# All tiles pass layer 0 before any passes layer 1, with layer 1's weights cast in DRAM

### What is the reference?

```python
def trunk_layer(x, c, s0, lb, ...):             # two layers, weights shared by prompt and sample
    shift, scale, gate = split(silu(c) @ w_ada + b_ada)
    h = rms_norm(x, norm_g) * (1 + scale) + shift
    u, v, z_a, q, f, i, z_b, g_a, g_b = split(h @ w_in)          # 1024 -> 9 x 1024
    y_a = gelu(u) * (tril(w_s) @ layer_norm(gelu(v)) + b_s) * silu(z_a)   # in chunks of 128
    o, s_new = hgrn2_recurrence(silu(q), k, i, log_f, s0)        # 8 heads, state 128 x 128
    y_b = rms_norm_head(o) * silu(z_b)
    m = sigmoid(g_a) * (y_a @ w_pa) + sigmoid(g_b) * (y_b @ w_pb)
    return x + gate * (m @ w_o), s_new, v
# per core: 2 prompt sequences of 2048 (zero state), 4 sample streams of 64 (given state);
# after layer 1 a final rms_norm; states of both groups and the sample's v are outputs too
```

### What does the change do?

Units now run through layer 0 for tiles 0, 1, 2, 3, 8, 4, 5, 6, 7, and then through layer 1 in the same order, so the sample stands between the two sequences. x of a prompt tile is stored to DRAM after layer 0 and loaded again before layer 1, through the same two buffers; the sample's x has a buffer of its own. Layer 0's weights are cast and kept as before. Layer 1's are not cast on the way into the buffers at all: its 24 blocks are copied with a cast from DRAM to DRAM, eight in each of units 5, 6 and 7, on GpSimd's queue, and are loaded from the scratch in every unit. Layer 1's six w_ada blocks move from units 1 and 2 to units 2 and 3. The DMA transposes begin at unit 4.

```diff
+LAYER = [0, 1, 2, 3, 8, 4, 5, 6, 7]
+UNITS = [(t, l) for l in range(2) for t in LAYER]
...
-ADA = {0: {11: (0, 4), 13: (0, 5)}, 1: {6: (1, 0), 9: (1, 1), 11: (1, 2), 13: (1, 3)}, 2: {11: (1, 4), 13: (1, 5)}}
+ADA = {0: {11: (0, 4), 13: (0, 5)}, 2: {6: (1, 0), 9: (1, 1)}, 3: {6: (1, 2), 9: (1, 3), 11: (1, 4), 13: (1, 5)}}
...
-    return b >= B_ADA or use_of(u) <= kept_at(b)
+    return b >= B_ADA or UNITS[u][1] == 0 and use_of(u) <= kept_at(b)
...
+def copied_at(u):
+
+    return range(8 * (u - 5), 8 * (u - 4)) if 5 <= u < 8 else range(0)
...
 def by_dma(u):
 
-    return u >= 8
+    return u >= 4
...
+    xsc = nc.dram_tensor("xsc", [NPT, 128, 8, 512], F32).ap()
...
+        in_wsc.update({(1, b): (d_l1, 16 * 24) for b in range(B_ADA)})
...
                 if q["p"] and q["first"]:
                     if q["seq"]:
-                        e.wait_ge(d_sp[l], 16)
+                        e.wait_ge(d_so, 64 * (l + 1))
                     e.memset(S[:, l], 0.0).then_inc(t_S0.sem, 1)
...
                 casts(u, 13)
+                for b in copied_at(u):
+                    e.dma_start(out=wsc[1, b], in_=wall[1, b]).then_inc(d_l1, 16)
...
+                    if u and i == (6 if early else 11 if q["p"] else 14):
+                        if early:
+                            e.wait_ge(t_xu.sem, t_xu.at(u, 0))
                         else:
-                            e.dma_start(out=xT[nx % 2][:, :, 0:256], in_=xs_d[:, :, :]).then_inc(d_x[nx % 2], 16)
+                            e.wait_ge(t_fy.sem, t_fy.at(LAYER.index(t1), 8))
+                        if t1 == NPT:
+                            if l1:
+                                e.dma_start(out=ys_d[:, :, :], in_=xs[:, :, :]).then_inc(d_ys, 16)
+                        else:
+                            e.dma_start(out=(yp_d if l1 else xsc)[t1], in_=xT[t1 % 2][:, :, :]).then_inc(d_y[t1 % 2], 16)
+                    if u and t1 != NPT and i == (11 if early else 14 if q["p"] else 17):
+                        n = PROMPT.index(u - 1)
+                        if n + 2 < len(PROMPT):
+                            tn, ln = UNITS[PROMPT[n + 2]]
+                            e.wait_ge(d_y[t1 % 2], 16 * (n // 2 + 1))
+                            e.dma_start(out=xT[tn % 2][:, :, :], in_=(xsc if ln else xp_d)[tn]).then_inc(d_x[tn % 2], 16)
```

More of the change, by code:

```diff
@@ L24, with __init__ @@
 class Tick:
-    def __init__(self, sem, p, s=None, first=2 * NPT, step=1):
-        self.sem, self.p, self.s, self.first, self.step = sem, p, p if s is None else s, first, step
+    def __init__(self, sem, counts, step=1):
+        self.sem, self.counts, self.step = sem, counts, step
     def at(self, rnd, k):
[L33 to L47, removed]
+        return self.step * (sum(self.counts[:rnd]) + k)
+LAYER = [0, 1, 2, 3, 8, 4, 5, 6, 7]
+UNITS = [(t, l) for l in range(2) for t in LAYER]
 UNIT_OF = {tl: u for u, tl in enumerate(UNITS)}
 NU = len(UNITS)
+PROMPT = [u for u, (t, l) in enumerate(UNITS) if t < NPT]
 def shape_of(t):
@@ L89, in is_cast @@
 def is_cast(u, b):
-    return b >= B_ADA or use_of(u) <= kept_at(b)
+    return b >= B_ADA or UNITS[u][1] == 0 and use_of(u) <= kept_at(b)
 def is_kept(u, b):
-    return b < B_ADA and use_of(u) == kept_at(b)
+    return b < B_ADA and UNITS[u][1] == 0 and use_of(u) == kept_at(b)
+def copied_at(u):
+    return range(8 * (u - 5), 8 * (u - 4)) if 5 <= u < 8 else range(0)
 def by_dma(u):
-    return u >= 8
+    return u >= 4
 def fi_order(NB):
@@ L165, in sem @@
             return es.enter_context(nc.semaphore(name))
-        xT = [sb(f"x{i}", [128, 8, 512]) for i in range(2)]
+        xT = [sb(f"x{i}", [128, 8, 512]) for i in range(2)]; xs = sb("xs", [128, 8, 256])
         hT = [sb(f"h{i}", [128, 8, 512], BF16) for i in range(2)]
@@ L227, in x_of, with x_tile @@
             t, l = UNITS[u]
-            if t == NPT and l == 0:
-                return fr[:, (0, 1, 6, 7)[c // 2], c % 2 * 256:(c % 2 + 1) * 256]
-            return xT[t % 2][:, c, :shape_of(t)["T"]]
+            return x_tile(t)[:, c, :]
+        def x_tile(t):
+            return xT[t % 2] if t < NPT else xs
         def v_half(u, tb, half):
@@ L240, in build_nc, with tick, rounds @@
         blocks = lambda a: a.rearrange("p (b t) -> p b t", t=128)
-        def tick(name, p, s=None, first=2 * NPT, step=1):
-            return Tick(sem(name), p, s, first, step)
+        def tick(name, p, s=None, when=lambda u: True, step=1):
+            return Tick(sem(name), [(p if t < NPT or s is None else s) if when(u) else 0 for u, (t, l) in enumerate(UNITS)], step)
+        def rounds(name, n):
+            return Tick(sem(name), [n] * NU)
+        second = lambda u: UNITS[u][1] == 1
+        on_pe = lambda u: not by_dma(u)
         full = sem("psum_full")
         t_q = tick("silu_q", 8); t_zb = tick("silu_zb", 8, 4); t_e = tick("exp_f", 8); t_L = tick("ln_f", 8)
-        t_sg = tick("sigmoid_f", 8, first=NPT); t_lf = tick("log_f", 8, first=NPT); t_Eq = tick("exp_q", 16, 8); t_ek = tick("exp_k", 8); t_fac = tick("factors", 2)
+        t_sg = tick("sigmoid_f", 8, when=second); t_lf = tick("log_f", 8, when=second); t_Eq = tick("exp_q", 16, 8); t_ek = tick("exp_k", 8); t_fac = tick("factors", 2)
         t_gv = tick("gelu_v", 8, 4); t_Zb = tick("state_bf16", 32); t_sq = tick("o_squared", 32, 16)
-        t_gu = tick("gelu_u", 8); t_z = tick("silu_za", 8); t_gt = tick("gate", 16); t_rn = tick("rstd_norm", 2, first=NU)
-        t_rf = tick("rstd_final", 2, first=NT); t_xs = tick("x_squared", 8); t_h = tick("h_chunk", 8, 32); t_cst = tick("act_const", 0)
+        t_gu = tick("gelu_u", 8); t_z = tick("silu_za", 8); t_gt = tick("gate", 16); t_rn = rounds("rstd_norm", 2)
+        t_rf = rounds("rstd_final", 2); t_xs = rounds("x_squared", 8); t_h = tick("h_chunk", 8, 32); t_cst = rounds("act_const", 0)
         s_ia = sem("i_scalar")
@@ L260, in build_nc @@
         t_ya = tick("y_a", 8); t_mp = tick("gated", 16); t_m = tick("merged", 8); t_xu = tick("x_next", 8, 32)
-        t_fy = tick("x_final", 8, first=NT); t_mod = tick("mod", 0); t_dc = tick("dve_const", 0); t_su = tick("setup", 0)
+        t_fy = rounds("x_final", 8); t_mod = rounds("mod", 0); t_dc = rounds("dve_const", 0); t_su = rounds("setup", 0)
         t_arg = tick("k_arg", 8); t_df = tick("frame_diffs", 4); t_kd = tick("kd", 8, 16)
         t_q2 = tick("q_cross", 8, 0); t_rg = tick("o_mean", 8, 4); t_rp = tick("o_rstd", 8, 4); t_zr = tick("z_rstd", 8, 4)
-        t_zu = tick("z_gu", 8); t_ns = tick("norm_sums", 15, first=NU); t_qs = tick("quick_sums", 7)
-        t_lv = tick("v_rstd", 8, 4); t_vo = tick("v_affine", 0, 4); t_S0 = tick("S_zero", 0)
+        t_zu = tick("z_gu", 8); t_ns = rounds("norm_sums", 15); t_qs = rounds("quick_sums", 7)
+        t_lv = tick("v_rstd", 8, 4); t_vo = tick("v_affine", 0, 4); t_S0 = rounds("S_zero", 0)
         d_cT = sem("d_cT"); d_pv = sem("d_pv"); d_c = sem("d_const"); d_k = sem("d_setup"); d_ada = [sem(f"d_ada{i}") for i in range(4)]
         d_p = [sem(f"d_cast{i}") for i in range(NW)]; d_st = [sem(f"d_kept{i}") for i in range(NW)]
-        d_w = [sem(f"d_w{i}") for i in range(NW)]; d_x00 = sem("d_x00"); d_x = [sem("d_x0"), sem("d_x1")]; d_y = [sem("d_y0"), sem("d_y1")]; d_xs = sem("d_x_sample")
+        d_w = [sem(f"d_w{i}") for i in range(NW)]; d_x00 = sem("d_x00"); d_x = [sem("d_x0"), sem("d_x1")]; d_y = [sem("d_y0"), sem("d_y1")]; d_xs = sem("d_x_sample"); d_ys = sem("d_y_sample")
+        d_l1 = sem("d_second_layer")
         d_bo = sem("d_bsp_out"); d_bs = tick("d_bsp", 1, step=16); d_sp = [sem("d_sp0"), sem("d_sp1")]
-        d_kt = [tick(f"d_kd_tok{i}", 0, 4, first=8, step=16) for i in range(2)]; d_yT = sem("d_y_feat")
+        d_kt = [tick(f"d_kd_tok{i}", 4, when=by_dma, step=16) for i in range(2)]; d_yT = sem("d_y_feat")
         d_s0 = sem("d_s0"); d_so = sem("d_so"); d_bc = sem("d_bc"); d_vo = sem("d_vo")
@@ L288, in y_landed, with s_zeroed, x_landed @@
             return 16 * sum(2 * shape_of(t)["NB"] for k, (t, l) in enumerate(UNITS[:u + 1]) if by_dma(k))
+        def s_zeroed(t, l):
+            return 3 * l + (1 if t < 4 else 2 if t == NPT else 3)
+        def x_landed(u):
+            n = PROMPT.index(u)
+            return 16 * (n // 2 + n % 2)
         order = weight_order()
@@ L328, in quick_round @@
             kind, n = tag
-            return 0 if kind == "norm" else 1 + n
+            return 0 if kind == "norm" else 1 + LAYER.index(n)
         ada_view = [a.rearrange("p (c t) -> p c t", c=8) for a in ada_land]
@@ L378, in stat @@
                 e.wait_ge(*sums_of(tag))
-                t2 = t_rn if tag[0] == "norm" else t_rf
-                p_ = bank(tag, t2, t2.at(tag[1], 1))
+                t2, rnd = (t_rn, tag[1]) if tag[0] == "norm" else (t_rf, LAYER.index(tag[1]))
+                p_ = bank(tag, t2, t2.at(rnd, 1))
                 closes(tag, e.matmul(p_[:, :T], lhsT=onesD[:], rhs=xa[:, 0, :T], start=True, stop=True))
@@ L609, in pe_prog @@
                     stat(("norm", u + 1), T)
```

(68 more changed lines are left out.)

12 lines of the change are left out of this document (6 added, 6 removed).

### What does the profiler show before the change?

How to read it: one execution, slowest core, us unless ns; L and a number is a source line. 1 busy time by engine, 2 the same in 40 slices (tenths; PEclk the granted TensorE clock), 3 DMA queues, 4 the chain that set the end, 5 groups by cost and what they waited for, 6 DMA issues and landing times.

```text
span 3343.5 us, 56774 instructions; the slowest of 8 cores (3308.7 to 3343.5 us)
## 1 busy us (share of the span) xinstructions
PE 3143.4 (94%) x18137; PEld 1576.3 (47%) x18462; DVE 2076.2 (62%) x3887; ACT 1630.6 (49%) x3978; POOL 1477.9 (44%) x1685
## 2 busy tenths in 40 slices
PE   5888999898999999999999999999999999979987
PEld 2444444444454544545454545444454545455545
DVE  4736548375484847667584748475766667467656
ACT  4524427264462626365463627373644555447463
POOL 3533516445353543535262525355452615363434
PEclk9999789999999999999999999999999999999999
DMA  8999967998787658667464544455465545685467
GB/s 161 193 187 172 179 133 127 183 170 208 161 235 186 188 164 194 159 189 227 166 210 154 157 165 149 160 176 167 161 201 173 152 161 150 225 272 199 147 215 251
DMA packets 170158, 604.29 MB, mean 181 GB/s; under 512 B 92176, under 2 KB 98704, under 8 KB 104720
## 3 DMA queue, kind: packets, MB, share of 16 engines
q1 hardware_dynamic: 148272, 445.44, 40.1%
q0 software_dynamic: 21600, 155.20, 27.7%
HBM read 648.82 MB, written 78.64 MB: 218 GB/s over the span
## 4 chain that ended last, share of the span: by engine, by line
PE 64%; DMA 11%; ACT 7%; DVE 6%; POOL 6%; issue 5%; POOLq 0%; DVEq 0%; ACTq 0%; SPq 0%
PE pb L406 45%; PE pb L413 13%; DMA sb_wb<-wall 8%; POOL sb_xa L1038 2%; DMA sb_wb<-wsc 2%; DMA wsc<-sb_wb 2%; ACT sb_h L642 1%; PE pb L500 1%; POOL sb_fr L1115 1%; DVE sb_fr L860 1%; ACT sb_ktl L698 1%; ACT sb_fr L691 1%; POOL sb_kd L1096 1%; PE pb L511 1%; PE pb L513 1%
## 5 line engine op out<-in xcount | busy, mean ns | idle before, releaser
L406 PE MATMUL pb<-sb_h,sb_wb 128*128 128x512 bf16 (+1 forms) x6743 | 1502.8, 372 | 84.8 <-DMA sb_wb<-wall 33.3
L406 PEld LDWEIGHTS pb<-sb_h,sb_wb 128*128 128x128 bf16 x6912 | 671.6, 99 | 799.3 <-issue 152.6
L413 PE MATMUL pb<-sb_wb,sb_h 128*128 128x512 bf16 x3168 | 752.7, 385 | 36.5 <-DMA sb_wb<-wall 20.3
L998 DVE SCALAR_TENSOR_TENSOR sb_fr<-sb_fr,pb 128x512 f32<-128x512 f32 (+1 forms) x288 | 189.6, 658 | 667.2 <-PE pb L406 667.2
L770 ACT ACTIVATE sb_fr<-pb 128x512 f32<-128x512 f32 (+1 forms) x288 | 164.4, 574 | 735.8 <-PE pb L406 644.7
L413 PEld LDWEIGHTS pb<-sb_wb,sb_h 128*128 128x128 bf16 x3264 | 316.2, 99 | 395.3 <-issue 61.4
L1115 POOL TENSOR_TENSOR sb_fr<-sb_fr 128x512 f32<-128x512 f32 (+1 forms) x144 | 174.3, 1211 | 546.1 <-DVE sb_fr L863 543.1
L406 PE MATMUL pb<-sb_gu,sb_wb 128*128 128x512 bf16 (+1 forms) x1138 | 261.5, 371 | 4.8 <-DVE sb_gu L986 4.0
L406 PE MATMUL pb<-sb_kdT,sb_wb 128*128 128x512 bf16 (+1 forms) x1125 | 260.8, 371 | 1.5
L406 PE MATMUL pb<-sb_vtok,sb_wb 128*128 128x512 bf16 (+1 forms) x1133 | 242.7, 370 | 3.0 <-DVE sb_vtok L1000 0.6
L1029 POOL DMA_DIRECT2D sb_wb<-wall x136 | 79.2, 584 | 371.2 <-PE pb L406 315.5
(11 more groups left out here) (155 smaller groups left out, 4706.1 us busy)
## 6 DMA issues: line engine op xcount, KB each, us to landing
sb_wb<-wsc SPq DMA_DIRECT2D x304, 1024.0 KB, 5.6
sb_wb<-wall POOLq DMA_DIRECT2D x136, 1024.0 KB, 13.1
wsc<-sb_wb SPq DMA_DIRECT2D x48, 1024.0 KB, 8.7
yp<-sb_x SPq DMA_DIRECT2D x8, 2048.0 KB, 9.0
sb_x<-xp SPq DMA_DIRECT2D x7, 2048.0 KB, 13.8
sb_Bsp<-bspd SPq DMA_DIRECT2D x17, 512.0 KB, 7.1
sb_x<-xp POOLq DMA_DIRECT2D x1, 2048.0 KB, 12.9
sb_x<-spw POOLq DMA_DIRECT2D x1, 2048.0 KB, 17.8
```

The costliest lines, as they stand in the source:

```text
L406: ins = e.matmul(p_[:, :T], lhsT=w_[:, kc, j * 128:(j + 1) * 128], rhs=src[:, kc, :T], start=kc == 0, stop=kc == 7)
L413: ins = e.matmul(p_[:, :], lhsT=h_[:, kc, tb * 128:(tb + 1) * 128], rhs=w_[:, kc, :], start=kc == 0, stop=kc == 7)
L998: e.scalar_tensor_tensor(out=gate[k % 4][:, :T], in0=gate[k % 4][:, :T], scalar=1.0, in1=pbank[where[("pm", u, k)]][:, :T], op0=ALU.add, o ...
```

### What were the times without the change?

| | us |
|---|---|
| profiled execution | 3345.07 |
| its span on the slowest core | 3343.5 (cores 3308.7 to 3343.5) |
| TensorE matmul busy | 3143.4 (94%) |
| VectorE busy | 2076.2 (62%) |
| ScalarE busy | 1630.6 (49%) |
| GpSimd busy | 1477.9 (44%) |
| chain that ended last: TensorE / DMA | 64% / 11% of the span |
| mean granted TensorE clock of the cores | 0.978 to 0.987 |

### What was predicted before the run?

Cast loads set the early pace and TensorE bounds the kernel once casts are over. Gains of 20, 16, 8 and 10 us less 8 for the tail took 46 us off 3334: predicted 3285 us, range 3235 to 3340.

### Did it help?

The edit cost 4.4% of the run time.

The fastest run of the changed kernel took 3469.89 us, and of the kernel before 3323.78 us; the ratio of the runs is 1.0435, with a 95% interval from 1.0404 to 1.0466. It is slower by over 4%, where 3285 us was forecast.

The account below looks back on a forecast made before the run.

Parts of the forecast that it names:

- The step that failed: Units 5 to 7: copies, 50 us of DMA per unit, lift its share from 0.53 to about 0.8; weights still in time.
- The gains: Fewer casts save 20, 16 and 8 us in units 1 to 3; prompt units 4 to 7 gain 10 in all.
- 186 us from a count of matmuls: A prompt unit with DMA transposes: 993 matmuls by the code, 186 us at TensorE's rate from 1600 to 2000 us.
- the sum: Whole kernel: 20 + 16 + 8 + 10 - 8 = 46 us off 3334.
- the wider tail: End of the kernel: the tail is 512 wide and not 256, costing 8 us more.
- The strongest way to slower: Units 5 to 7: eight copies starve weight loads and transposes, 30 us each; about 3380 us; over 2% slower 0.08.
- That the DMA transposes from unit 4 leave no room: Units 5 to 7: early DMA transposes leave copies no room; undoing them there gives 3420 us or less; no chance given.
- That the order of the units or x through DRAM cost the time: Whole kernel: these, or early DMA transposes, cost the time; without copies 3440 us or more; no chance given.

### Why was the prediction wrong?

**The main cause.** The 24 copies of layer 1's weights from DRAM to DRAM made the kernel slower. The three units that hold them took 222, 226 and 222 us, where a prompt unit with nothing in its way takes 178: 135 us more in all (135 to 167 on four cores), while the whole core lost 115. With the copies taken out and layer 1's casts put back into its own first units, and all else as changed, the same units took 174 to 178 us on every core. The loss is TensorE waiting for weights: 123 us of its waits in these three units are for loads from the scratch, and the rest of the 135 goes with the lower granted clock there (0.90 to 0.91 in the mean).

**The step that failed.** The prediction added the copies' DMA time to the mean share of a unit, 50 us of some 180, came to 0.8, and concluded that weights would still come in time. Two things in it were wrong. First the size: a copy took 8 us of all 16 engines (0.73 of 89 us for eight), not the 6.3 of a cast into SBUF, and the unit without copies stood at 0.58, not 0.53. The DMA was busy 153 to 174 us in the three units (0.69 of 222, 0.77 of 226, 0.77 of 222), which is 0.86 to 0.98 of the 178 us that TensorE needs. The larger part is the averaging. In a run whose copies read bf16, 39 us of DMA time for eight, the DMA was busy 127 to 150 us in these units, about the 0.8 that was foreseen, and they were still 24 to 30 us longer each. Eight copies go out within 4 us, and for the next 90 us the DMA is full; the loads of weights get the share that the packets give them and not the share that they need. While the first burst's copies ran, the two queues moved 256 and 303 packets with data, of 32768 bytes for a copy and 8192 for a load, and the loads had 13% of the engines. TensorE uses up a block of weights in 178 / 24 = 7.4 us and has four buffers; it stood still for 19 and then for 23 us, and its granted clock fell to a mean of 0.78 in the 100 us around it. The Trainium skill says in "DMA: Bandwidth & Descriptors", section "Queues, rings and completion order", that each engine takes turns between queues a whole packet at a time; the 256 and 303 are near that, if what the trace calls a packet is what the page does, which no run here shows.

**DMA time and packets.** Both matter, and the runs do not tell which weighs more. With copies that read bf16, and so take 0.60 of the DMA time, in the same bursts, the 135 us fell to 82 (77 to 89 over the cores). With the DMA time as it was, but rows set apart so that a packet holds 8192 bytes, the loads had 34% of the engines and the 135 us fell to 103 (84 to 127). Issued one by one with large packets they fell to 103 (86 to 112), and six per unit in four units, small and one by one, to 88 (67 to 93). So the shape and the place of the copies are worth a third to a half of the loss. When they no longer come in a burst, the transposes suffer: waits for transposed keys of 34 us appear with the copies spread, and of 47 us with them in four units; in the change there is none among TensorE's waits. Lighter copies that are also spread, or an arrangement that spares loads and transposes both, were not tried.

**The gains were real but partly over-sized.** For units 1, 2 and 3, 20, 16 and 8 us were forecast; the trace gives 10, 1 and 14, the 10 with some doubt, since unit 1 took from 209 to 234 us on the eight cores before. A prompt unit with DMA transposes was put at 186 us from a count of matmuls; it takes 178.2. So what left prompt units 4 to 7 of the kernel before, the casts and TensorE's transposes, was worth 36 us (189.1, 182.5, 189.1 and 188.3 against 178.2 each). With the copies' 135 us set aside, the changed kernel would be 3458.5 - 135.3 = 3323 us on this core, 20 below the one before. That is an estimate, but it says that even free copies would not have given the 46 us that were forecast.

**What the sum left out.** A layer-1 unit that follows another layer-1 unit takes about 184 us and not 178. Before, layer-1 units stood in pairs, with one such unit to a pair; now eight prompt tiles of layer 1 follow each other but for the sample. By the units' lengths these eight take 26 us more than the last eight prompt units of the kernel before. The trace shows a wait of TensorE for VectorE's masked scores seven times, 17.5 us in all, against three times and 5.2 us before, which is 12 of the 26. Why VectorE is late there was only read from the code (it also applies the final norm of the tile before), not tried. The two sample units take 10 us more together, and the wider tail 5 where 8 was forecast. Minus 25 (units 1 to 3) and 36, plus 135, 26, 10 and 5 is the 115 us.

**The strongest way to slower was the right one.** The sentence that copies issued at once might starve weight loads in units 5 to 7 had the mechanism, with 30 us each and 3380 us; it was 45 each. It was given 8% and should have had more, since the rows showed an uncrowded DMA only as a mean. It had the transposes starved too; in the change no wait for one is among TensorE's waits.

**The rivals.** That the DMA transposes from unit 4 leave no room falls: with TensorE transposing again in units 5 to 7 the kernel took 3475 us and those units 233 to 236. That the order of the units or x through DRAM cost the time in these units falls with the 174 to 178 us that they took without copies. But taking the copies out didn't make the kernel fast: with layer 1's casts back in its first units it took 3465 to 3489 us, since the first two of those units took up to 258 us on one core. On the core read, the DMA was busy 224 us in the first of them, and TensorE waited 51 us for transposed keys; that casts beside DMA transposes are the cause was argued from these waits, and no run put TensorE's transposes back there. The work of casting layer 1's weights is paid for in both places that were tried.

### What carries over to other kernels?

Add up DMA time for the stretch in which a burst is in flight, not for the stage around it: here a stage with a mean share of 0.7 to 0.8 held some 75 us in which the loads on the critical path got 13%. Where two queues share the engines, compare bytes per packet before bytes per second, and look for the transfers with the smallest packets: here the loads of 8192 bytes waited beside copies of 32768, and the transposes, in packets of 256 bytes, beside copies or casts that were spread. And a transfer moved off a crowded stage is no gain until the stage that receives it has been checked for what else it asks of the DMA there.

### What did the runs show of the hardware?

- Two queues that both had work moved data packets in roughly equal numbers: 256 to 303 with packets of 32768 and 8192 bytes while the copies of a burst ran (75 us), 815 to 773 with 8192 in both (80 us). It is not exact: with 65536 beside 8192 it was 128 to 227 (48 us).
- A cast of a contiguous block from DRAM to DRAM went out in packets of 32768 bytes, counted at the written side. Rows 256 bytes apart made it 8192. The Trainium skill has a packet as preferably at most 4096 bytes ("DMA: Bandwidth & Descriptors", section "SWDGE vs HWDGE vs iDMA"); the copies' packets, as this trace counts them, are eight times that.
- Packet size hardly changed the engines' time for the same copies: 65 us for eight with large packets, 63 with small. Reading bf16 with no cast, and not float32, did, to 39 us.
